# Start addresses of the weight tiles and of four activation stages, moved within 64 bytes

### What does this kernel compute?

```python
def swiglu(x, w_gate_up, w_down):
    gu = x @ w_gate_up
    gate, up = gu[..., :D_FF], gu[..., D_FF:]
    return (jax.nn.silu(gate) * up) @ w_down

    for i in range(DEPTH):                       # DEPTH = 4, first kind
        kind, j = i % N_MIXERS, i // N_MIXERS
        ...                                      # h = attention of this kind
        x = layer_norm(DN_ALPHA * x + h, ln_g[i, 0], ln_b[i, 0])
        x = layer_norm(DN_ALPHA * x + swiglu(x, w_gate_up[i], w_down[i]), ln_g[i, 1], ln_b[i, 1])

    for layer in range(DEPTH_2):                 # DEPTH_2 = 2, second kind
        h = rmsnorm(x, attn_norm_g[layer])
        proj = h @ w_in[layer]
        ...
        x = x + merged @ w_out[layer]
        h = rmsnorm(x, ffn_norm_g[layer])
        up = causal_dwconv(h @ ffn_w_up[layer], ffn_conv_w[layer], ffn_conv_b[layer])
        gate, val = jnp.split(up, 2, axis=-1)
        x = x + (jax.nn.silu(gate) * val) @ ffn_w_down[layer]
```

### What was edited?

The rings of weight buffers grow from 2048 to 2112 values a buffer, and each buffer's tile begins 0, 8, 4, 12 or 2 values (0, 32, 16, 48 or 8 bytes) into it; `raw` and `wlo` of one buffer share their start. `xh` grows from 2056 to 2120 values, which leaves the remainder of `xl` and of all later buffers as it was. With the new offsets the remainders (`xh`, `xl`), in bytes, are (0, 0) in stage 1, (16, 0) in stage 3, (8, 8) in stage 5 and (4, 36) in stage 7; all other stages keep theirs. No instruction is added or removed.

```diff
@@ -155,6 +155,8 @@
 NRAW, NHL = 5, 4
+LOW_AT, HIGH_AT = (0, 8, 4, 12, 2), (0, 8, 4, 12)
+ACT_AT = {1: (8, 0), 3: (12, 16), 5: (10, 18), 7: (9, 25)}
 NT = len(PLAN)
@@ -2732,15 +2734,18 @@
-        self.acts = sb("xh", [128, 2056], F32R), sb("xl", [128, 2104], F32R)
+        self.acts = sb("xh", [128, 2120], F32R), sb("xl", [128, 2104], F32R)
...
         with ExitStack() as loaded:
-            self.raw = [sb(f"raw{i}", [128, 2048], F32, loaded) for i in range(NRAW)]
-        self.wlo = several(NRAW, "wlo", [128, 2048], F32R)
-        self.whi = several(NHL, "whi", [128, 2048], F32R)
+            raw = [sb(f"raw{i}", [128, 2112], F32, loaded) for i in range(NRAW)]
+        wlo = several(NRAW, "wlo", [128, 2112], F32R)
+        whi = several(NHL, "whi", [128, 2112], F32R)
+        self.raw = [r[:, at:at + 2048] for r, at in zip(raw, LOW_AT)]
+        self.wlo = [w[:, at:at + 2048] for w, at in zip(wlo, LOW_AT)]
+        self.whi = [w[:, at:at + 2048] for w, at in zip(whi, HIGH_AT)]
@@ -2813,7 +2818,7 @@
     def act(self, x):
-        places = (8, 0) if x in (0, 2, 4, 6) else (0, 24)
+        places = (8, 0) if x in (0, 2, 4, 6) else ACT_AT.get(x, (0, 24))
         return [a[:, at:at + 2048].rearrange("p (k n) -> p k n", k=8) for a, at in zip(self.acts, places)]
```

### What does the profiler show before the change?

One profiled execution on the slowest core, in us unless ns is written; L12 is line 12 of the kernel. 1 busy time (PEld: TensorE's weight loads), 2 busy tenths in 40 slices (PEclk: granted clock), 3 DMA queues, 4 the chain that ended last, 5 costly groups with the idle time before them and its releaser, 6 DMA issues.

```text
span 2357.0 us, 36716 instructions
## 1 busy us (share of the span) xinstructions
PE 2318.0 (98%) x15344; PEld 2077.0 (88%) x15344; DVE 1455.3 (62%) x2209; ACT 1305.4 (55%) x1958; POOL 334.5 (14%) x307
## 2 busy tenths in 40 slices
PE   7999999999999999999999999999999999999999
PEld 6799978888899888998789988899899898998998
DVE  6654555546654546556764577576687676765875
ACT  5554465555644556445564467464665675655654
POOL 0100032212100413001010003333000022530000
PEclk9999999999999999999999999999999999999999
DMA  6255543333455534555245544344455453444553
GB/s 266 90 213 182 181 175 143 142 128 125 180 196 183 194 142 163 186 196 201 100 179 190 186 176 159 137 155 164 177 195 182 174 184 126 168 155 161 199 195 125
DMA packets 58181, 398.93 MB, mean 169 GB/s; under 512 B 6816, under 2 KB 7072, under 8 KB 11680
## 3 DMA queue, kind: packets, MB, share of 16 engines
q1 hardware_dynamic: 56864, 393.75, 46.0%
q10 hardware_dynamic: 1152, 2.83, 0.3%
HBM read 395.51 MB, written 1.05 MB: 168 GB/s over the span
## 4 chain that ended last, share of the span: by engine, by line
PE 89%; DVE 5%; ACT 4%; issue 1%; POOL 0%; DMA 0%; SPq 0%; ACTq 0%; DVEq 0%; POOLq 0%
PE b L1281 14%; PE b L1283 13%; PE b L1282 13%; PE b L1179 12%; PE b L1180 12%; PE b L1181 12%; PE b L1184 6%; PE b L1188 4%; DVE wlo L1929 2%; ACT b L1575 1%; ACT whi L1579 1%; PE b L1247 1%; PE b L1248 1%; DVE xb L2225 1%; PE b L1257 0%
## 5 line engine op out<-in xcount | busy, mean ns | idle before, releaser
L1929 DVE TENSOR_TENSOR wlo<-raw,whi 128x2048 fp32r<-128x2048 f32 x362 | 843.6, 2335 | 449.4 <-ACT whi L1579 449.1
L1579 ACT ACTIVATE whi<-raw 128x2048 fp32r<-128x2048 f32 x362 | 690.4, 1912 | 429.9 <-PE b L1283 233.6
L1281 PE MATMUL b<-xh,whi 128*128 128x256 f32 x2560 | 723.9, 283 | 0.6
L1283 PE MATMUL b<-xh,wlo 128*128 128x256 f32 x2560 | 712.6, 278 | 0.0
L1282 PE MATMUL b<-xl,whi 128*128 128x256 f32 x2560 | 712.0, 278 | 0.0
L1281 PEld LDWEIGHTS b<-xh,whi 128*128 128x128 f32 x2560 | 480.4, 188 | 5.3 <-DVE wlo L1929 2.8
L1282 PEld LDWEIGHTS b<-xl,whi 128*128 128x128 f32 x2560 | 481.4, 188 | 1.9
L1283 PEld LDWEIGHTS b<-xh,wlo 128*128 128x128 f32 x2560 | 481.2, 188 | 0.0
L1179 PE MATMUL b<-whi,xh 128*128 128x512 f32 x640 | 262.9, 411 | 1.4 <-DVE wlo L1929 1.4
L1179 PE MATMUL b<-whi,oh 128*128 128x512 f32 x656 | 259.0, 395 | 0.6 <-DVE ol L2216 0.6
L1180 PE MATMUL b<-wlo,oh 128*128 128x512 f32 x656 | 256.1, 390 | 0.0
(11 more groups left out here) (237 smaller groups left out, 2931.5 us busy)
## 6 DMA issues: line engine op xcount, KB each, us to landing
raw<-in_w SPq DMA_DIRECT2D x362, 1024.0 KB, 4.8
gt<-in_rows SPq DMA_DIRECT2D x8, 512.0 KB, 4.0
bt<-in_rows SPq DMA_DIRECT2D x8, 512.0 KB, 4.9
abq<-in_rows ACTq DMA_DIRECT2D x2, 768.0 KB, 6.3
x<-in_x SPq DMA_DIRECT2D x1, 1024.0 KB, 6.5
bc<-in_rows SPq DMA_DIRECT2D x4, 256.0 KB, 5.3
out<-x SPq DMA_DIRECT2D x4, 256.0 KB, 2.3
msk<-in_masks SPq DMA_DIRECT2D x1, 768.0 KB, 21.3
```

The costliest lines, as they stand in the source:

```text
L1281: pe.matmul(out, wh[:, k, cs], ah[:, kk, :], start=kk == 0 and s == 0, stop=False, skip_group_check=True)
L1283: last = pe.matmul(out, wl[:, k, cs], ah[:, kk, :], start=False, stop=final and k == 3, skip_group_check=True)
L1579: return ac.activation(out, i, ACT.Copy)
L1929: ve.tensor_tensor(B.wlo[r][:, :], B.raw[r][:, :], B.whi[s][:, :], ALU.subtract).then_inc(sem["loV"], 1)
```

### How fast was the old version?

| | before |
|---|---|
| time, median of 3 runs | 2359.89 us (2359.66 to 2361.32) |
| span of the profiled execution | 2357.0 us |
| mean granted TensorE clock | 0.999 |
| TensorE matmuls busy | 2318.0 us (98%), 15344 matmuls |
| TensorE weight loads busy | 2077.0 us (88%) |
| VectorE, ScalarE busy | 1455.3 us (62%), 1305.4 us (55%) |
| chain of waits that ended last | 89% TensorE, 5% VectorE, 4% ScalarE, 1% issue |
| weight tile load, issue to landing | 4.8 us for 1024 KB |

### What was expected?

TensorE's matmul stream, 98% busy, was taken to bound the kernel; 2360 + 23 - 3 gave about 2380 us, put at 2377 us since distances of 4 to 16 bytes may cost nothing, range 2355 to 2398 us.

### Faster or slower?

The kernel now needs 0.85% more time.

The changed kernel took 2380.03 us (median of 4 runs, 2378.62 to 2380.86), beside 2359.77 us before: ratio 1.0085, 95% interval 1.0070 to 1.0099. It is slower by 20 us.

The account below looks back on a forecast made before the run.

Parts of the forecast that it names:

- the 512-column term: Weight matmuls of 512 columns, 4464 in number: half pay 6.6 ns as their weight tiles leave the activations' remainder, +15 us.
- the 256-column term: Of the 7680 matmuls of 256 columns with `xh` and `xl`, a third lose 3 ns, +8 us.
- TensorE bounds, and only the step can move: TensorE's matmul stream, 98% busy: no instruction added, only the matmul step can move; loads, ScalarE and VectorE have room.
- The gain beside `oh` and `yq`: 768 matmuls of 256 columns win 1 to 2 us, the 233 ns ones of stage 8 a little; 3 us in sum.
- The remainder by 64 bytes as the measure: Operand starts compared by remainder by 64 bytes: equal remainders step by 227 ns at 512 columns, 32 bytes apart by 233.
- The way to the other side: Only equal remainders collide, stage 8's 233 ns is other traffic, 512 columns gain: 2354 us; faster by over 0.2% given 0.17.

### Why was the prediction right?

The prediction was 2377 us, slower, in a range of 2355 to 2398; measured were 2380.03 us. The main cause is that TensorE is busy for 98% of the span, that its step from one matmul to the next depends on where the streamed operand lies against the stationary one, and that the change moved these against each other: over the same 15344 matmuls the steps of the 512-column ones grew by 10.9 us and those of the 256-column ones by 11.4 us net, with waits and all other matmuls 1.1 us shorter, 21.2 us in sum. With the scattered weights alone the kernel took 2375.17 us, with the moved activations alone 2368.40 us, beside 2359.03 us before in the same runs. With only the weights moved by 32 bytes, none scattered, the 512-column step beside `oh` went from 227.8 to 233.3 ns and the kernel took 2376.97 us. Part of the good number is luck: the 512-column term came out 4 us too high and the 256-column term 5 us too low.

- **TensorE bounds, and only the step can move: right.** The time to split a tile stayed (ScalarE 1912 and 1914 ns, VectorE 2335 and 2330), a weight load landed in 4.8 us in both, and idle time did not grow. Other engines' traffic does not set the step either: before, the 256-column steps with `xh` and `xl` took 117.1 ns while VectorE worked and more than eight DMA packets were in flight, and 116.9 ns with VectorE, ScalarE and most DMA quiet. The Trainium skill, page "SBUF — State Buffer", section "SBUF: two separate sides", says that engine and DMA accesses cannot contend with each other; these steps agree.
- **512 columns lose when the weights leave the activations' remainder: right, a little oversized.** The prediction put half of 4464 matmuls at +6.6 ns, +15 us; measured were +10.9 us over 4201 steps, 2.6 ns each. Moving all weights by 32 bytes, with nothing else changed, took the step from 227.8 to 233.3 ns, which is the cost that was assumed. Scattered, the mean was 231.7 ns: many of the new distances cost only 3 to 5 ns. But no tile gets the good step back. In the 24-matmul stretches of the feed-forwards, the first five steps before average 228 to 236 ns and all later ones 227; scattered, each place averages 231 to 233, and past the fifth matmul each tile steps by 230 to 236.
- **256 columns lose a little: right in direction, undersized.** A third losing 3 ns, +8 us, was the term; it measured +12.6 us. The 3 ns had been read from record lengths of one of the three matmuls of a product; the mean steps, 117.1 ns with `xh` and `xl` and 119.9 with `oh`, bear them out. Scattered weights cost every such stage about 1.0 us (117.1 to 118.1 ns), and the activations of the third and fourth feed-forward, 8 and 4 bytes off, cost 2 to 3 us more, which is what the term lacked. The prediction left distances of 4 to 16 bytes as perhaps free, and there its size failed: with weights and activations both moved 4 bytes, every distance between them kept, the kernel took 2414.89 us and each 256-column matmul 120.8 ns instead of 117.1. The cost lies in the streamed operand: activations at 4 bytes streaming past weights at 0 stepped by 123.1 ns, and `oh` at 0 streaming past weights at 4 bytes by 118.2, less than the 119.9 before. The Trainium skill, page "SBUF — State Buffer", section "Specifications (TRN2)", states cachelines of 16 bytes and a penalty for each cross to a new line. By that a start off a line would cost by itself: the streamed operand at 4 bytes agrees in sign, and the stationary one showed no such cost.
- **The gain beside `oh` and `yq`: right, oversized.** It was put at 3 us together with the 512-column matmuls that were at 233 ns. 119.9 to 118.3 ns gave 1.2 us, and the two mixing stages whose 512-column steps were 233 ns before won 0.7 us.
- **The remainder by 64 bytes as the measure: wrong, and its harm small by luck.** With all weights at the activations' remainder by 64 bytes but 64 bytes apart by 128, the 256-column step was 117.8 ns; at 0 apart by 128 it was 119.9. By 64 bytes some scattered tiles would have met the activations of the unmoved stages; by 128 bytes none did, and these stages lost 1.0 ns a matmul all the same, just what a third losing 3 ns comes to. A remainder by 128 bytes orders the stage means at 256 columns but is not complete: the three matmuls of one product, at the same distance by it, stepped by 119.1, 116.4 and 116.0 ns before.
- **The way to the other side, that only equal remainders collide and the 233 ns were other engines' traffic: refuted.** (Its own terms, 10 us won and 3 ns on a quarter of 7680 matmuls lost, come to about 2356 us, not 2354.) The second attention's input products, whose step was 227 ns, went to 233 ns when their activations alone were put 64 bytes away, with the traffic as it was.

The two halves do not add up (16.1 + 9.4 = 25.5 us, measured together 20.3). The first feed-forward holds half of the gap and shows why: its activations moved onto the weights' remainder cost 2.7 us when all weights lay there (119.9 ns); scattering the weights alone cost 0.9 us there, and both together only 1.0 us (118.2 ns). A kernel with everything moved by 32 bytes together took 2359.18 us, ratio 0.9999, so it was no question of single buffers, but of pairs.

The Trainium skill, page "TensorE: Matmul & The Clock Gate", section "Part 2: What happens when you issue a matmul", says that loading the next weights takes no SBUF read bandwidth from the running matmul, as TensorE has two read ports. Here the measurement decides otherwise in a small way: the same matmuls beside `oh` stepped by 119.9 or 118.3 ns at 256 columns, and by 227.8 or 233.3 at 512, with nothing changed but a move of the weights by 32 bytes. That the two reads meet in the same part of memory is the likeliest reading; no run here shows it directly.

### What carries over to other kernels?

Where TensorE is busy all the time and each matmul loads new weights, the start addresses of the two operands are worth one look: steps in the timeline, by shape, at two or three distances of 32 bytes, and then all pairs of one shape on the best one. Here most 512-column matmuls wanted distance 0 and 256 columns 32 or 96 bytes, by 128, and scattering the buffers lost both. Keep the streamed operand off a start at 4 bytes: with weights and activations there, the kernel took 2.3% longer. Apart from the scattered weights, starts at 8 and 16 bytes were run only for the activations of one feed-forward each, with high and low parts at unlike distances (118.7 and 117.9 ns beside unmoved weights, 117.1 before), so their own price is open. One kernel with another offset in each stage gives several distances in one run, when its stages are read one by one.

### What did the runs show of the hardware?

- The step depends on the distance between streamed and stationary operand, counted by 128 bytes: at 256 columns 119.9 ns at 0, 116.7 at 32, 117.8 at 64, 117.1 at 96, with starts at multiples of 32 bytes; at 512 columns 227 at 0 and 233 to 234 at 32, 64 and 96.
- The remainder by 128 bytes is not all. `oh` and `ol` at 0 beside weights at 32 stepped by 118.3 ns, `xh` and `xl` at 0 beside weights at 32 by 117.1; and 512 columns of weights 64 bytes from the activations stepped by 233 ns in the second attention but by 229 in a long stretch of stage 8, the first mixing stage, when all weights were 32 bytes up (233 before, there). In each pair the second case has its high and low activations 128 bytes apart by 256, and the first does not. Whether that is the reason was not tested.
- A start at 4 bytes in both operands adds 3.7 ns to 256 columns and, to 512 columns of weights, 9 to 11 ns where the distance is 0 and 1.5 ns in the first mixing stage. It costs in the streamed operand: at 256 columns the streamed one alone at 4 bytes stepped by 123.1 ns and the stationary one alone by 118.2; at 512 columns the streamed one alone stepped by 238 ns and the stationary one alone by 232, which is no more than a distance of 32 bytes costs.
- After a break the 512-column stream at distance 0 steps by 228 to 236 ns on its first five matmuls, and then by 227 ns. With the weights 32 bytes away nothing like it shows: the steps stay between 231 and 236 ns throughout.
